# The S5 scan: the turned drive summed in PSUM by identity products on TensorE instead of on VectorE

**Profile.** The page is one execution under the profiler, slowest core; times in us unless marked ns, Lnnn a source line. Parts: engine busy times, 40 slices in busy tenths (PEclk is TensorE's granted clock), DMA queues, the critical chain, the costliest instruction groups (busy, mean ns, idle before and its releaser), DMA issues. The chain is left out here.

```text
span 3239.4 us, 48991 instructions
## 1 busy us (share of the span) xinstructions
PE 2759.5 (85%) x18790; PEld 2486.7 (77%) x18796; DVE 1771.1 (55%) x2589; ACT 1260.5 (39%) x2071; POOL 575.1 (18%) x443
## 2 busy tenths in 40 slices
PE   7995788889978988899899885679979888888897
PEld 6995333489968867799789884479979777778797
DVE  3556999755546544455455565355556633334554
ACT  2443444444434433344244452234434722223343
POOL 1001555400036400000000012010018222221000
PEclk9997877899989988899999996589989888888899
DMA  4453000045524442155245341034525300002352
GB/s 155 151 178 127 1 0 1 26 145 174 188 76 134 160 131 39 53 182 183 89 143 182 137 143 65 15 105 156 194 97 185 111 1 1 1 1 92 108 188 94
DMA packets 101124, 340.84 MB, mean 105 GB/s; under 512 B 15888, under 2 KB 20528, under 8 KB 100336
## 3 DMA queue, kind: packets, MB, share of 16 engines
q1 hardware_dynamic: 100976, 338.85, 31.9%
HBM read 337.71 MB, written 1.10 MB: 105 GB/s over the span
## 5 line engine op out<-in xcount | busy, mean ns | idle before, releaser
L134 PE MATMUL ps<-h_high,hi 128*128 128x256 f32 x2936 | 849.0, 289 | 32.2 <-DVE h_low L190 19.4
L111 DVE TENSOR_TENSOR lo<-raw,hi 128x1024 fp32r<-128x1024 f32 x537 | 654.2, 1231 | 385.4 <-ACT hi L101 384.9
L101 ACT ACTIVATE hi<-raw 128x1024 fp32r<-128x1024 f32 x623 | 649.9, 1055 | 514.5 <-PE ps L136 514.5
L135 PE MATMUL ps<-h_low,hi 128*128 128x256 f32 x2936 | 838.0, 285 | 0.0
L136 PE MATMUL ps<-h_high,lo 128*128 128x256 f32 x2936 | 837.7, 285 | 0.0
L134 PEld LDWEIGHTS ps<-h_high,hi 128*128 128x128 f32 x2936 | 570.4, 194 | 48.0 <-DVE h_low L190 21.7
L135 PEld LDWEIGHTS ps<-h_low,hi 128*128 128x128 f32 x2936 | 571.0, 194 | 1.8 <-issue 1.7
L136 PEld LDWEIGHTS ps<-h_high,lo 128*128 128x128 f32 x2936 | 570.7, 194 | 0.0
L135 PE MATMUL ps<-hidden_l,hi 128*128 128x256 f32 x1056 | 298.8, 283 | 0.0
L136 PE MATMUL ps<-hidden_h,lo 128*128 128x256 f32 x1056 | 298.3, 282 | 0.0
L134 PE MATMUL ps<-hidden_h,hi 128*128 128x256 f32 x1056 | 296.1, 280 | 0.0
(11 more groups left out here) (399 smaller groups left out, 4651.8 us busy)
## 6 DMA issues: line engine op xcount, KB each, us to landing
raw<-in_weights SPq DMA_DIRECT2D x623, 512.0 KB, 3.3
at_bias<-bias_group SPq DMA_DIRECT2D x64, 64.0 KB, 2.6
consts<-in_consts SPq DMA_DIRECT2D x1, 1794.5 KB, 9.1
x<-in_x SPq DMA_DIRECT2D x1, 1024.0 KB, 4.9
s_b_raw<-in_s_b SPq DMA_DIRECT2D x1, 1024.0 KB, 4.9
s_c_raw<-in_s_c SPq DMA_DIRECT2D x1, 1024.0 KB, 6.9
at_bias<-bias_groups SPq DMA_DIRECT2D x16, 64.0 KB, 2.8
out<-x SPq DMA_DIRECT2D x1, 1024.0 KB, 3.9
```

Of the source, the lines that this page charges most:

```text
L101: act.activation(k.hi[:, item % CUT, :], k.raw[:, item % RAW, :], ACT.Copy).then_inc(k.item_rounded, 1)
L111: engine.tensor_tensor(k.lo[:, item % CUT, :], k.raw[:, item % RAW, :], k.hi[:, item % CUT, :].bitcast(F32), ALU.subtract)\
L134: pe.matmul(out, wh, xh, start=start, stop=False, **more)
L135: pe.matmul(out, wh, xl, start=False, stop=False, **more)
```

**Old kernel.**

| what | value |
|---|---|
| median of 3 runs | 3243.79 us |
| lowest and highest of them | 3236.15 and 3245.69 us |
| span of the profiled execution | 3239.4 us |
| TensorE products, busy | 2759.5 us (85%) |
| VectorE, busy | 1771.1 us (55%) |
| ScalarE, busy | 1260.5 us (39%) |
| GpSimd, busy | 575.1 us (18%) |
| readout records of the S5 scan (L693) | first start 329.8 us, last start 622.7 us, 512 of them |

**Computes.**

```python
def _s5_direction(u, lam_re, lam_im, log_dt, b_re, b_im, c_re, c_im, reverse):
    lam = lax.complex(lam_re, lam_im)
    dt = jnp.exp(log_dt)[:, None]
    lam_bar = jnp.exp(lam * dt)
    b_bar = ((lam_bar - 1.0) / lam)[..., None] * lax.complex(b_re, b_im)
    bu = lax.complex(jnp.einsum('bsgp,gnp->bsgn', u, b_bar.real),
                     jnp.einsum('bsgp,gnp->bsgn', u, b_bar.imag))
    a = jnp.broadcast_to(lam_bar, bu.shape)
    def combine(e1, e2):
        a1, x1 = e1
        a2, x2 = e2
        return a1 * a2, a2 * x1 + x2
    _, hs = lax.associative_scan(combine, (a, bu), axis=1, reverse=reverse)
    return jnp.einsum('gpn,bsgn->bsgp', lax.complex(c_re, c_im), hs).real
```

**Patch.** The two multiplications by cosine and sine are made one step ahead, into a double-buffered `mod`. TensorE then adds the four products: two with the identity matrix for the real half, one with the identity and one with its negative for the imaginary half, into PSUM banks 5 and 6 in turn. The two scans read those banks; `bm` in SBUF and the two elementwise instructions that filled it are gone. The angles are made two steps ahead. Tables keep their three buffers.

```diff
+TURNED_BANKS = 5, 6
...
+                def turned(q):
+                    if q >= 2:
+                        pe.wait_ge(s_scan.s, q - 1)
+                    pe.wait_ge(s_free.s, q + 1)
+                    for a in range(2):
+                        out = k.ps[:, TURNED_BANKS[q % 2], a * T:(a + 1) * T]
+                        pe.matmul(out, const(k, "ident"), mod[:, q % 2, 0, a, :], start=True, stop=False)
+                        mm = pe.matmul(out, minus[:, :] if a else const(k, "ident"), mod[:, q % 2, 1, 1 - a, :], start=False, stop=True)
+                    mm.then_inc(s_bm.s, 1)
                 drive(0)
                 drive(1)
+                turned(0)
                 for q, (kt, j, d) in enumerate(order):
                     if q + 2 < ST:
                         drive(q + 2)
+                    if q + 1 < ST:
+                        turned(q + 1)
...
-                angle(0)
-                for q, (kt, j, d) in enumerate(order):
-                    c = cidx(kt, j, d)
-                    if q + 1 < ST:
-                        angle(q + 1)
+                def turn(q):
                     s = q % 2
...
                     dve.wait_ge(s_bu.s, q + 1)
                     dve.wait_ge(s_tab.s, q + 1)
-                    dve.tensor_tensor(mod[:, 0, :, :], bu, cosb, ALU.mult)
-                    dve.tensor_tensor(mod[:, 1, :, :], bu, sinb, ALU.mult).then_inc(s_free.s, 1)
-                    dve.wait_ge(s_free.s, q + 1)
-                    dve.tensor_tensor(bm[:, s, 0, :], mod[:, 0, 0, :], mod[:, 1, 1, :], ALU.add)
-                    dve.tensor_tensor(bm[:, s, 1, :], mod[:, 0, 1, :], mod[:, 1, 0, :], ALU.subtract).then_inc(s_bm.s, 1)
+                    dve.tensor_tensor(mod[:, s, 0, :, :], bu, cosb, ALU.mult)
+                    dve.tensor_tensor(mod[:, s, 1, :, :], bu, sinb, ALU.mult).then_inc(s_free.s, 1)
+
+                dve.tensor_scalar(minus[:, :], const(k, "ident"), -1.0, None, ALU.mult)
+                angle(0)
+                angle(1)
+                turn(0)
+                for q, (kt, j, d) in enumerate(order):
+                    c = cidx(kt, j, d)
+                    s = q % 2
+                    if q + 2 < ST:
+                        angle(q + 2)
+                    if q + 1 < ST:
+                        turn(q + 1)
+                    bm = k.ps[:, TURNED_BANKS[s], :].rearrange("p (a n) -> p a n", a=2)
                     dve.wait_ge(s_bm.s, q + 1)
                     if q >= 2:
                         dve.wait_ge(s_prod.s, q - 1)
                     rb = spread(r[:, c:c + 1], 1, T)
                     for a in range(2):
                         if d == 0:
-                            mm = dve.tensor_tensor_scan(g[:, s, a, :], rb, bm[:, s, a, :], 0.0, ALU.mult, ALU.add)
+                            mm = dve.tensor_tensor_scan(g[:, s, a, :], rb, bm[:, a, :], 0.0, ALU.mult, ALU.add)
...
```

More of the change, by code:

```diff
@@ L658, in s5 @@
         with nc.sbuf_tensor([P, 2, 2, T], F32) as ph, nc.sbuf_tensor([P, 2, 3, T], F32) as ang, \
-                nc.sbuf_tensor([P, 3, 2, T], F32) as tab, nc.sbuf_tensor([P, 2, 2, T], F32) as mod, \
-                nc.sbuf_tensor([P, 2, 2, T], F32) as bm, nc.sbuf_tensor([P, 2, 2, T], F32) as g, \
+                nc.sbuf_tensor([P, 3, 2, T], F32) as tab, nc.sbuf_tensor([P, 2, 2, 2, T], F32) as mod, \
+                nc.sbuf_tensor([P, P], F32) as minus, nc.sbuf_tensor([P, 2, 2, T], F32) as g, \
                 nc.sbuf_tensor([P, 2, 2, 2, T], F32) as prod, nc.Block() as block:
@@ L755, in _ @@
                         if d == 0:
-                            mm = dve.tensor_tensor_scan(g[:, s, a, :], rb, bm[:, s, a, :], 0.0, ALU.mult, ALU.add)
+                            mm = dve.tensor_tensor_scan(g[:, s, a, :], rb, bm[:, a, :], 0.0, ALU.mult, ALU.add)
                         else:
-                            mm = dve.tensor_tensor_scan(g[:, s, a, ::-1], rb, bm[:, s, a, ::-1], 0.0, ALU.mult, ALU.add)
+                            mm = dve.tensor_tensor_scan(g[:, s, a, ::-1], rb, bm[:, a, ::-1], 0.0, ALU.mult, ALU.add)
                     mm.then_inc(s_scan.s, 1)
```

**Predicted.** TensorE's ten products, 4.3 us a step, were the new floor, the chain nearly equal; 0.2 to 0.3 us a step gained over 64 steps, less a few us, gave about 13 us: 3231 us, between 3217 and 3268 us.

**Outcome.** Run time went up by 0.61%.

| | before | after |
|---|---|---|
| median | 3240.75 us (4 runs) | 3261.24 us (4 runs, 3254.39 to 3264.51) |
| ratio | 1 | 1.0061, 95% interval 1.0044 to 1.0077 |
| span of the profiled execution | 3239.4 us | 3262.4 us (its own time is 3264.51 us) |

The change made the kernel slower by 20.5 us. The two traces place most of it in the S5 scan. From ScalarE's last table load ahead of the scan to the first one behind it, the stage took 325.6 us before (298.26 to 623.88) and 340.6 us after (299.56 to 640.19), 15.0 us more.

What follows compares the result with a forecast made beforehand.

Steps and rivals of the forecast that it cites:

- a falling clock: TensorE in the S5 scan: clock down a fifth of the time, ten products about 5.2 us a step; slower's chance 0.21.
- VectorE set the pace before: S5 scan, 64 steps: VectorE sets their pace at 4.60 us each, with the sum on VectorE part of that.
- moving the sum takes well over 1.5 us a step off it: VectorE in the scan: both halves of the sum leave, well over 1.5 us a step, so it no longer sets the pace.
- most of the first half was a wait for GpSimd: Sum on VectorE before the change: its first half took 1.40 us, read as mostly waiting for GpSimd at the SBUF.
- ten products make 4.3 us on TensorE: TensorE in each scan step: four added products beside six, 0.43 us each back to back, 4.3 us as new floor.
- the forecast gain of 0.2 to 0.3 us a step: S5 scan: each step shortens by 0.2 to 0.3 us, 13 to 19 us over 64 steps.
- the chain over scan, GpSimd and TensorE: Scan, GpSimd's products, TensorE's ten products and handovers: 8.6 to 8.8 us for two steps, 4.3 to 4.4 us each.
- TensorE's clock stays up: TensorE in the scan: the clock was expected to stay up, since TensorE will hardly idle.
- filling the pipeline costs a few us: S5 scan: a few us come off the 13 to 19 us gain for filling the pipeline and short clock dips.

**Why the prediction missed: TensorE paid for three changes of weight shape in every step.**

The prediction was 3231 us, faster; measured were 3261.24 us, against 3240.75 us before, 0.6% slower. The direction was wrong. That the stated range (3217 to 3268 us) held the time is luck: no term of the sum stood for what cost the time, no sum leads to the top of the range, and the one slow case that was priced, a falling clock with 3282 us, lies above it.

**The main cause.** With the sum moved to it, TensorE sets the pace of the S5 scan, and its step is 4.82 us instead of the 4.3 us that twenty records at 0.216 us add up to. In each step it goes from weights of 128x32 (rows x columns, the readout) to 32x128 (drive) to 128x128 (sum) and back, and the changes cost 0.20, 0.19 and 0.12 us by the starts of the records, some 0.50 us together. At each of them the first weight load starts together with its product instead of ahead of it. With 128x128 weights everywhere, the same number of products and the same waits, the step fell to 4.35 us and the kernel to 3230.2 us, faster than before. With the drive's weights alone made 128x128 (the readout's left small) it was 4.65 us, with the readout's alone 4.71 us. With the small weights kept, and the waits of a step gathered ahead of the readout, it stayed at 4.82 us. VectorE's step before was 4.63 us, so 4.82 us is a loss and 4.35 us would have been a gain. Over 61 steps the loss is 11.7 of the 15.0 us that the stage became longer.

The Trainium skill, page "TensorEngine Tiling (Array Packing)", section "Tiling Modes", says that changing the tiling mode drains TensorE, where changing only the tile does not. The traces fit this for the mode: a change of shape cost 0.09 us ahead of the first record and 0.02 to 0.10 us ahead of the second; that the array empties meanwhile is not shown. For the tile alone the head of the scan has a case, at a granted clock of 0.50. The kernel before issues three drives there, two on rows 0 to 31 and the third on rows 32 to 63; the kernel after issues only the first two ahead of the sum:

```profile
320.52 3.91 PE L679 MATMUL ps<-h,s_bT 32*128 32x256 f32 x12 [30.25 <-PEq L583]
321.81 3.75 PE L680 MATMUL ps<-h,s_bT 32*128 32x256 f32 x8 [30.23 <-PEq L584]
```

The third drive's four records made the stretch only 0.16 us longer: they ran beside those of the second, whose starts stayed 0.43 us apart.

**That VectorE set the pace before, and that moving the sum takes well over 1.5 us a step off it: right.** VectorE was busy for 68.96 of 70 us before and for 44.08 us after. In the kernel before, the first half of the sum took 1.40 us and the second 0.41 us, for the same shape. That most of the first half was a wait for GpSimd, as the prediction read it, the same kernel shows: in six steps the first half began just behind GpSimd's products and took 0.42 to 0.43 us. One of them:

```profile
470.35 2.68 POOL L773 TENSOR_TENSOR prod<-g,tab 128x512 f32<-128x512 f32 x2 [2.01 <-DVE g L758]
...
473.12 0.43 DVE L748 TENSOR_TENSOR bm<-mod 128x256 f32<-128x256 f32 x1
```

The kernel after bears it out: VectorE's angle took 0.40 us when it began ahead of GpSimd's products and 1.33 us when it began under them. Timeline of that kernel, one step behind an output, which delays the angle, and one without:

```profile
481.62 2.68 POOL L792 TENSOR_TENSOR prod<-g,tab 128x512 f32<-128x512 f32 x2 [2.24 <-DVE g L777]
481.83 1.33 DVE L745 SCALAR_TENSOR_TENSOR ang<-ph 128x256 f32<-128x256 f32 x1
...
486.28 0.40 DVE L745 SCALAR_TENSOR_TENSOR ang<-ph 128x256 f32<-128x256 f32 x1
486.44 2.58 POOL L792 TENSOR_TENSOR prod<-g,tab 128x512 f32<-128x512 f32 x2 [2.15 <-DVE g L775]
```

The Trainium skill, page "GPSIMD Engine Reference", section "Specifications", names contention with VectorE's instructions that have two inputs in SBUF; the angle and the sum have two, and the multiplications by cosine and sine, which read one input from PSUM, kept their 0.68 to 0.69 us beside a busy GpSimd.

**That ten products make 4.3 us on TensorE, the new floor: this is the step that failed.** TensorE did become the limit, but its step measured 4.82 us: the price of 0.43 us a product was taken from a dense stretch in which all weights have one shape, and the changes of shape were put at nothing where they cost 0.50 us a step. The price holds in that stretch and with 128x128 weights everywhere (4.32 us from readout to readout), not in a step that mixes three shapes. With it the forecast gain of 0.2 to 0.3 us a step became a loss of 0.19 us. The trace before showed it already, hidden behind VectorE's pace. One drive in the timeline of the kernel before:

```profile
479.83 0.72 PEld L679 LDWEIGHTS ps<-h,s_bT 32*128 32x128 f32 x4 [0.41 <-issue]
479.83 1.13 PE L679 MATMUL ps<-h,s_bT 32*128 32x256 f32 x4
```

Four records last 1.13 us where those of the drive with 128x128 weights last 1.03 us, and the weight load starts with the product instead of ahead of it.

**That the chain over scan, GpSimd and TensorE takes 8.6 to 8.8 us for two steps: short by the same changes of shape, and not the limit.** (The terms named add up to 8.56 us; nothing is given for the upper end.) With half of the sum's products left out, TensorE's step by its records is 3.96 us and the step measured 4.12 us, with TensorE now waiting for GpSimd. That is 8.2 us for two steps, and the two products left out, 0.86 us of TensorE's time, make it 9.1 us with the three changes of shape and 8.6 us without them, by estimate: less than the 9.65 us that TensorE itself needs for two steps.

**That TensorE's clock stays up: right, and so the way to slower was another than the fall of the clock that was named.** The granted clock was 1.00 (2.4 GHz) from 335 us to the end of the scan, with no gap between TensorE's records, where it had been 0.80 on average before. A mean of 1.00 went with a slower kernel.

**That filling the pipeline costs a few us: right.** The first two sums run at half the clock ahead of the first readout (a granted clock of 0.50 up to 335 us), as this window of the kernel after shows:

```profile
318.00:336.00 18.00, 13.47 (x31) 9.05 (x32) 10.44 (x19) 9.76 (x24) 2.58 (x2) 0.52 0.00 0
```

From the table load ahead of the scan to the second pair of scans it took 36.0 us after (299.56 to 335.55) and 32.1 us before (298.26 to 330.37), 3.9 us more.

**The sum.** 61 steps at 0.192 us more are 11.7 us, the filling 3.9 us, the end of the stage 0.6 us less: the 15.0 us that the traces show in the stage. The other 5.5 us of the difference of medians were not traced to the change. The code behind the stage is the same and took 2599 us in the profiled execution before and 2606 us in the one after, within the 2596 to 2608 us that it took in the seven kernels traced. The version with the waits gathered, with the same step of 4.82 us, was 16.5 us slower than the kernel before measured beside it.

**What to carry to other kernels.**

A product's price from a dense stretch holds only while the weights keep their shape in the array: where products of different shapes alternate, count the changes in a step and price each from the starts of the records around it, since busy time does not show them (TensorE was busy for 70 of 70 us). When work moves onto an engine that was idle for a sixth of the time, take its new step from the distances between its own records in that stage, not from counts times a price elsewhere. And where shapes have to alternate, one may ask whether the small products could carry weights of the large shape: here that cost nothing in streaming time (0.216 us a record in all shapes) and took 0.47 us from a step; a version for use, with zeros in the other rows and columns of the weights, was not tried. Nor was the other way, to issue small products of one shape on different rows together, as the three drives at the head of the scan happened to run.

**What the runs showed of the hardware.**

- A change of the weights' shape cost 0.19 to 0.20 us into 128 columns and 0.12 us into 32 columns, at the full clock and with f32 products of 256 columns. It made no difference whether the rows or the columns changed, nor whether a wait stood there, and the costs added up to within 0.02 us a step.
- Products on other rows with weights of the same shape ran beside those ahead of them: at half the clock, twelve records on two tiles took 3.91 us where eight on one took 3.75 us.
- With weights of one shape the load of the next product ran under the one before it even across a wait that was already met: each load of 0.19 us was covered, and the records stood 0.216 us apart without exception from 470 to 481 us in the kernel with one shape.
- A VectorE instruction with two SBUF inputs that began early under a GpSimd product of 1.3 us was held: the angle took 1.33 us and the first half of the sum 1.41 us (medians of 6 and 56), against 0.40 and 0.42 us otherwise. One with an input from PSUM was not (0.68 to 0.69 us).
